# Own rows read through a register, own and output tiles in spare homes, expert numbers in eights, and 22 products without a reader

### Which function is being tuned?

```python
def second_block(x, ...):
    h_res = jnp.concatenate([meta, x], axis=1)          # 16 + 256 rows
    hn = _rmsnorm(h_res, norm_mix[layer])
    z = hn @ w_in[layer]
    mq, mk, mv, mo, mi, mf, fq, fk, fv, ff = jnp.split(z, splits, axis=-1)
    qk = jax.nn.silu(_causal_dwconv(jnp.concatenate([mq, mk], axis=-1), conv_qk[layer]))
    ...                                                  # y_m, y_f: the two kinds of heads
    h_res = h_res + jnp.concatenate([y_m, y_f], axis=-1) @ w_out[layer]
    h_res = h_res[:, N_META:]
    h_res = h_res + _peer(_rmsnorm(h_res, norm_ffn[layer]), peer_query[layer], ...)

def block(xb):                                           # inside _peer, 8 heads, top 16 of 128 x 128
    qh = (xb @ w_query).astype(jnp.float32).reshape(tb, PEER_HEADS, 2, PEER_HALF)
    scores = jnp.einsum('thpc,hpnc->thpn', qh, keys32)
    val, idx = lax.top_k(scores, PEER_TOPK)
    cand = (val[:, :, 0, :, None] + val[:, :, 1, None, :]).reshape(tb, PEER_HEADS, PEER_TOPK * PEER_TOPK)
    ...
    top_s, pos = lax.top_k(cand, PEER_TOPK)
    gate = jax.nn.softmax(top_s, axis=-1).reshape(tb, PEER_HEADS * PEER_TOPK)
    u = u_emb[ids]
    act = jax.nn.gelu(jnp.einsum('ted,td->te', u, xb).astype(jnp.float32), approximate=False)
    w = (gate * act).astype(xb.dtype)
    return jnp.einsum('te,ted->td', w, v_emb[ids])
```

### What does the change do?

The own rows' first index is read into a VectorE register and used as a column offset, in place of the masked sums on GpSimd and VectorE. The five own tiles q0 to q3 and fq0 come to the five early homes outside the ring, and the query tiles that had those homes come when fq0 has been used; two more query tiles go to `xT`, and two output tiles to `xsn` and `xgain`. The query product works on unscaled rows, and the row's scale is applied to its result. The expert numbers are handed on in eights. TensorE multiplies the last four gathered tiles and adds the residual, and the copies and stores at the end are divided between VectorE and ScalarE. `hold_clock` issues 22 products in all whose results nobody reads, in groups of 3 to 5 behind real ones. The product of the meta rows moves between the two row tiles of each step.

```diff
-MIX_ORDER = ("in0 in1 in2 in3 in4 q0 q1 in5 q2 q3 in6 fq0 fq1 in7 fq2 fq3 "
-             "in8 og0 in9 og1 in10 og2 in11 og3 in12 in13 in14 in15").split()
+AHEAD_FREE, AHEAD_X, AHEAD_LATE = 5, 2, 6
+AHEAD = AHEAD_FREE + AHEAD_X + AHEAD_LATE
+
+MIX_ORDER = "in0 in1 in2 in3 in4 in5 in6 fq1 in7 fq2 fq3 in8 og0 in9 og1 in10 og2 in11 og3 in12 in13 in14 in15".split()
+OWN_ORDER = "q0 q1 q2 q3 fq0".split()
+OUT_RING = 6
...
     plan["peer_ahead"] = (at, AHEAD)
+    plan["out_ahead"] = (at + AHEAD, KC - OUT_RING)
+    plan["own_ahead"] = (at + AHEAD + KC - OUT_RING, len(OWN_ORDER))
...
+        x_flat = xT[:, :, :].rearrange("p a b -> p (a b)")
+        ahead += [x_flat[:, i * D:(i + 1) * D] for i in range(AHEAD_X)]
         ahead += [arena[:, mix_at + i * D:mix_at + (i + 1) * D] for i in range(4)]
         ahead += [early[:, 0, :], early[:, 1, :]]
         assert len(ahead) == AHEAD
+        own_home = dict(zip(OWN_ORDER, ahead))
+        out_home = [xsn, xgain]
...
+                if n == mixed_at("in8"):
+                    sp.wait_ge(sums_done, 6)
+                    for i, home in enumerate(out_home):
+                        sp.dma_start(home, stream[plan["out_ahead"][0] + i]).then_inc(once_in, 16)
...
+                if label in own_home:
+                    pe.wait_ge(ahead_in, 16 * AHEAD_FREE)
+                    return v3(own_home[label], 512)
...
+            def hold_clock(n):
+
+                for _ in range(n):
+                    nc.tensor.matmul(ps[:, 3, 0:P], ident, ident, start=True, stop=True)
...
+            hold_clock(3)
             pe.wait_ge(y_ok, 1)
             nc.tensor.transpose(ps[:, 6, 0:P], yf, ident).then_inc(yt_done, 1)
+            hold_clock(4)
             pe.wait_ge(y_ok, 2)
             nc.tensor.transpose(ps[:, 4, 0:P], hn, ident).then_inc(yt_done, 1)
-            pe.wait_ge(own_ok, OWN_Y)
+            pe.wait_ge(xn_ok, OWN_Y)
             for c in range(KC):
                 nc.tensor.matmul(ps[c // 2 * OWN:(c // 2 + 1) * OWN, 5, c % 2 * P:(c % 2 + 1) * P], ysel[:, c, :], ident,
                                  start=(c % 2 == 0), stop=False, tile_position=(0, c // 2 * OWN))
             for i, k in enumerate(OUT_ORDER):
-                n = plan["mix_o"][0] + i
                 if i % 4 == 0:
                     pe.wait_ge(y2_ok, i // 4 + 1)
-                w_wait(pe, n)
+                if i < OUT_RING:
+                    n = plan["mix_o"][0] + i
+                    w_wait(pe, n)
+                    w = ring[:, n % RING, :]
+                else:
+                    pe.wait_ge(once_in, 48 + 16 * (KC - OUT_RING))
+                    w = out_home[i - OUT_RING]
                 for s in range(HPC):
-                    last = nc.tensor.matmul(strip(5, s, QUARTER), v3(y2T, OWN)[:, k, :], ring[:, n % RING, quarter(s)],
+                    last = nc.tensor.matmul(strip(5, s, QUARTER), v3(y2T, OWN)[:, k, :], w[:, quarter(s)],
                                             start=False, stop=(i == KC - 1), tile_position=(0, s * OWN))
-                last.then_inc(tile_done, 1)
-
-
-
-            pe.wait_ge(xsn_ok, 1)
+                if i < OUT_RING:
+                    last.then_inc(tile_done, 1)
+            last.then_inc(pq_done, 1)
+
+
+
             for c in range(KC):
-                last = nc.tensor.transpose(ps[:, 6, c * OWN:(c + 1) * OWN], xsn[0:OWN, c * P:(c + 1) * P], ident[0:OWN, 0:OWN])
+                if c == 0:
+                    hold_clock(5)
+                    pe.wait_ge(res_ok, 1)
+                if c == KC // 2:
+                    pe.wait_ge(own_in, 1)
+                last = nc.tensor.transpose(ps[:, 6, c * OWN:(c + 1) * OWN], x_own[0:OWN, c * P:(c + 1) * P], ident[0:OWN, 0:OWN])
             last.then_inc(yt_done, 1)
+            hold_clock(3)
             pe.wait_ge(y2_ok, 3)
             xpv, qhv = v3(x_pT, OWN), v3(qhT, P)
...
+                if k == 5:
+                    pe.wait_ge(xsn_ok, 1)
+                    nc.tensor.matmul(ps[:, 2, 0:1], con("spread")[0:OWN, :], colw[0:OWN, PRSTD:PRSTD + 1], start=True, stop=True).then_inc(pq_done, 1)
             last.then_inc(pq_done, 1)
-            pe.wait_ge(qrow_ok, 3)
+            hold_clock(4)
+            pe.wait_ge(qrow_ok, PROW)
             for m in range(4):
                 last = nc.tensor.transpose(ps[:, 1, m * P:(m + 1) * P], prow[:, m * P:(m + 1) * P], ident)
             last.then_inc(qt_done, 1)
             pe.wait_ge(late_in, 48)
-            pe.wait_ge(qrow_ok, 4)
...
-            pe.wait_ge(used, 4 * PK)
             pe.wait_ge(r_ok, 10)
-            for a in range(2):
+            for s in range(HPC):
+                nc.tensor.matmul(strip(3, s, QUARTER), ident[0:OWN, 0:OWN], x_own[0:OWN, quarter(s)], start=True, stop=False,
+                                 tile_position=(0, s * OWN))
+
+            def fold(a):
+
                 for s in range(HPC):
-                    last = nc.tensor.matmul(strip(3, s, QUARTER), con("fold"), accv[:, a, quarter(s)], start=(a == 0), stop=(a == 1),
-                                            tile_position=(0, s * OWN))
+                    nc.tensor.matmul(strip(3, s, QUARTER), con("fold"), accv[:, a, quarter(s)], start=False, stop=False, tile_position=(0, s * OWN))
+
+            foldv = v3(qhT, OWN)
+            pe.wait_ge(fin_ok, 1)
+            for i in range(PE_LAST):
+                n = 4 * PK - PE_LAST + i
+                pe.wait_ge(rows_in[n % GRING], 16 * (n // GRING + 1))
+                for s in range(HPC):
+                    last = nc.tensor.matmul(strip(3, s, QUARTER), foldv[:, i, :], gathered[:, n % GRING, quarter(s)], start=False,
+                                            stop=(i == PE_LAST - 1), tile_position=(0, s * OWN))
+                if i == PE_LAST - 2:
+                    pe.wait_ge(used, 4 * PK - PE_LAST)
+                    fold(0)
+                    fold(1)
             last.then_inc(fold_done, 1)
...
+            act.wait_ge(pq_done, OUT_DONE)
+            for s in range(2, HPC):
+                last = nc.scalar.activation(x_own[0:OWN, quarter(s)], strip(5, s, QUARTER), ACT.Copy)
+            last.then_inc(own_in, 1)
+            act.wait_ge(own_in, 1)
...
+            act.wait_ge(fold_done, 1)
+            for s in range(2, HPC):
+                last = nc.scalar.activation(x_rep[0:OWN, quarter(s)], strip(3, s, QUARTER), ACT.Copy)
+            last.then_inc(own_in, 1)
+            act.wait_ge(own_in, 2)
+            act.dma_start(out[:, 512:1024], x_rep[0:OWN, 512:1024]).then_inc(out_sem, 16)
...
+                pool.dma_start(ahead[i], stream[plan["own_ahead"][0] + i]).then_inc(ahead_in, 16)
+            pool.wait_ge(xn_ok, OWN_X)
+            pool.wait_ge(small_done, GH + 3)
+            pool.wait_ge(ahead_in, 16 * AHEAD_FREE)
+            for i in range(AHEAD_FREE, AHEAD_FREE + AHEAD_X):
                 pool.dma_start(ahead[i], stream[n_tiles + i]).then_inc(ahead_in, 16)
...
-            blocks = xT[:, :, :].rearrange("p c (b o) -> p c b o", o=OWN)
-            chosen = picked.rearrange("p (c b o) -> p c b o", c=KC, o=OWN)
-            plink(nc.gpsimd.tensor_tensor(chosen, blocks, bcast(sel.unsqueeze(1).unsqueeze(3), KC, NCORE, OWN), ALU.mult))
-            plink(nc.gpsimd.tensor_tensor(chosen[:, :, 0:4], chosen[:, :, 0:4], chosen[:, :, 4:8], ALU.add))
-            plink(nc.gpsimd.tensor_tensor(chosen[:, :, 0:2], chosen[:, :, 0:2], chosen[:, :, 2:4], ALU.add))
...
-            plink(nc.gpsimd.tensor_tensor(xo[:, :, 0:CONVP], few[:, :, 0, :], few[:, :, 1, :], ALU.add))
-            plink(nc.gpsimd.tensor_tensor(xo[:, :, CONVP:OWNC], ysel, bcast(gfg2[:, :].unsqueeze(2), KC, OWN), ALU.mult))
-            plink(nc.gpsimd.tensor_tensor(xo[:, :, 0:CONVP], xo[:, :, 0:CONVP], bcast(gfg2[:, :].unsqueeze(2), KC, CONVP), ALU.mult))
...
+            pool.wait_ge(pq_done, FQ0_DONE)
+            for i in range(AHEAD_FREE):
+                pool.dma_start(ahead[i], stream[n_tiles + i]).then_inc(ahead_in, 16)
             pool.wait_ge(og_ok, 1)
-            plink(nc.gpsimd.tensor_tensor(og, og, par("g_m"), ALU.mult))
+            nc.gpsimd.tensor_tensor(og, og, par("g_m"), ALU.mult).then_inc(og_g_ok, 1)
             pool.wait_ge(tile_done, at("mix_in", 15) + 1)
-            for i in range(AHEAD_FREE, AHEAD):
+            for i in range(AHEAD_FREE + AHEAD_X, AHEAD):
                 pool.dma_start(ahead[i], stream[n_tiles + i]).then_inc(ahead_in, 16)
 
             for n in range(4 * PK):
-                if n < 2 * PK and n % PK == 0:
-                    pool.wait_ge(ids_ok, n // PK + 1)
+                if n < 2 * PK and n % 8 == 0:
+                    pool.wait_ge(ids_ok, n // 8 + 1)
                 if n >= GRING:
                     pool.wait_ge(used, n - GRING + 1)
...
+            first_own = nc.vector.value_load(owt[0:1, oplan["first"][0]:oplan["first"][0] + 1].bitcast(I32), min_val=0, max_val=SEQ - OWN)
...
+            own_cols = bass.ds(first_own + (META - CONVP), OWNC)
```

(108 more changed lines are left out.)

122 lines of the change are left out of this document (47 added, 75 removed).

### What did one profiled run look like?

One profiled execution on the slowest core, in us unless ns is written; L12 is line 12 of the kernel. 1 busy time (PEld: TensorE's weight loads), 2 busy tenths in 40 slices (PEclk: granted clock), 3 DMA queues, 4 the chain that ended last, 5 costly groups with the idle time before them and its releaser, 6 DMA issues.

```text
span 955.9 us, 16263 instructions; the slowest of 8 cores (949.1 to 955.9 us)
## 1 busy us (share of the span) xinstructions
PE 781.7 (82%) x6570; PEld 700.9 (73%) x6570; DVE 689.8 (72%) x1178; ACT 476.0 (50%) x814; POOL 120.2 (13%) x131
## 2 busy tenths in 40 slices
PE   4999999999999999999999999999987994500000
PEld 3877699999999998768899999999976653100000
DVE  3695468877878889954547888888876653587677
ACT  4565457655556667974647655555643432100000
POOL 0000000000000006200000000000051001077760
PEclk9999999999999999998999999999999998755555
DMA  8552255555555554253037555555566437189994
GB/s 267 186 187 100 67 175 175 180 191 184 188 188 183 192 170 141 89 160 105 1 104 240 179 190 186 186 189 182 194 202 210 185 135 257 55 275 327 316 336 157
DMA packets 48314, 172.85 MB, mean 181 GB/s; under 512 B 5520, under 2 KB 6928, under 8 KB 47984
## 3 DMA queue, kind: packets, MB, share of 16 engines
q1 hardware_dynamic: 36672, 129.93, 40.6%
q0 software_dynamic: 10800, 39.33, 12.7%
q10 hardware_dynamic: 768, 2.57, 1.1%
HBM read 170.62 MB, written 0.13 MB: 179 GB/s over the span
## 4 chain that ended last, share of the span: by engine, by line
PE 70%; DVE 9%; POOL 8%; DMA 6%; issue 4%; ACT 3%; POOLq 0%; DVEq 0%; SPq 0%; ACTq 0%
PE ps L583 10%; PE ps L585 10%; PE ps L584 9%; POOL arena L1932 7%; PE ps L613 6%; PE ps L611 6%; PE ps L612 6%; PE ps L1319 3%; PE ps L823 2%; DMA arena<-peer_v,ids 2%; DVE ring_lo L568 2%; DMA early<-stream 2%; DMA ring<-stream 2%; PE ps L630 1%; PE ps L1071 1%
## 5 line engine op out<-in xcount | busy, mean ns | idle before, releaser
L583 PE MATMUL ps<-ffn_x_hi,ffn_hi 128*128 128x256 f32 x672 | 188.6, 281 | 0.0
L585 PE MATMUL ps<-ffn_x_hi,ring_lo 128*128 128x256 f32 x672 | 188.3, 280 | 0.0
L584 PE MATMUL ps<-ffn_x_lo,ffn_hi 128*128 128x256 f32 x672 | 187.2, 279 | 0.0
L568 DVE TENSOR_TENSOR ring_lo<-ring,ffn_hi 128x1024 fp32r<-128x1024 f32 x132 | 160.2, 1217 | 3.3 <-ACT ffn_hi L561 3.1
L561 ACT ACTIVATE ffn_hi<-ring 128x1024 fp32r<-128x1024 f32 x132 | 138.9, 1055 | 36.0 <-PE ps L613 29.9
L583 PEld LDWEIGHTS ps<-ffn_x_hi,ffn_hi 128*128 128x128 f32 x672 | 126.0, 188 | 0.1
L584 PEld LDWEIGHTS ps<-ffn_x_lo,ffn_hi 128*128 128x128 f32 x672 | 126.0, 187 | 0.0
L585 PEld LDWEIGHTS ps<-ffn_x_hi,ring_lo 128*128 128x128 f32 x672 | 125.8, 187 | 0.0
L1415 PE MATMUL ps<-xT,cst 128*32 128x256 f32 x16 | 1.9, 634 | 122.0 <-DVE xT L2658 122.0
L613 PE MATMUL ps<-hT_hi,ring_lo 128*128 128x256 f32 x352 | 98.9, 281 | 0.0
L612 PE MATMUL ps<-hT_lo,ffn_hi 128*128 128x256 f32 x352 | 98.6, 280 | 0.0
(11 more groups left out here) (592 smaller groups left out, 1983.1 us busy)
## 6 DMA issues: line engine op xcount, KB each, us to landing
ring<-stream SPq DMA_DIRECT2D x241, 512.0 KB, 3.5
arena<-stream POOLq DMA_DIRECT2D x8, 512.0 KB, 9.2
prm<-params SPq DMA_DIRECT2D x1, 1060.0 KB, 14.5
xT<-x_in ACTq DMA_DIRECT2D x2, 512.0 KB, 8.8
arena<-keys ACTq DMA_DIRECT2D x1, 1024.0 KB, 9.9
early<-stream POOLq DMA_DIRECT2D x2, 512.0 KB, 17.4
cst<-consts SPq DMA_DIRECT2D x1, 969.0 KB, 17.6
arena<-arena SPq DMA_DIRECT2D x4, 128.0 KB, 2.4
```

The costliest lines, as they stand in the source:

```text
L568: nc.vector.tensor_tensor(ring_lo[:, n % RING, :], ring[:, n % RING, :], W_HI[name][tile % HI].bitcast(F32), ALU.subtract).then_inc(lo_ok, 1)
L583: nc.tensor.matmul(ps[:, bank, 0:width], w_hi[:, c, :], x_hi[:, c, :], start=(c == 0), stop=False)
L584: nc.tensor.matmul(ps[:, bank, 0:width], w_hi[:, c, :], x_lo[:, c, :], start=False, stop=False)
L585: last = nc.tensor.matmul(ps[:, bank, 0:width], w_lo[:, c, :], x_hi[:, c, :], start=False, stop=(c == KC - 1))
```

### How long did it take before?

| | |
|---|---|
| time, median of 3 runs | 958.89 us (958.64 to 961.4) |
| profiled execution: its own time, and the span of its slowest core | 957.81 us, 955.9 us |
| busy, share of the span | TensorE 82%, VectorE 72%, ScalarE 50%, GpSimd 13% |
| TensorE on the mixer's columns and rows | 703.7 to 791.7 us |
| GpSimd issues the six late query tiles | from 792.18 us |
| 32 output-projection products end, 64 query products begin and end | 806.9, 813.6, 822.3 us |
| first 16 expert numbers ready, first gather issued | 835.5, 835.8 us |
| last gather issued, last one landed | 926.4, 948.7 us |

### What did the forecast say?

Bounds in turn: mixer hand-overs of own rows and weight tiles, query-tile transfer, VectorE choosing first experts, expert-row gather. 3 + 4 + 6.6 + 1 + 2.7 + 3 = 20.3 us, kept nearly whole: 939 us, range 931 to 947.

### What happened to the run time?

Run time went down by 1.2%.

The changed kernel takes 948.25 us (median of 4 runs, 944.19 to 951.41) where the kernel before takes 958.76 us in the same comparison. The ratio is 0.9883, with a 95% interval of 0.9852 to 0.9914. It is faster by 10.5 us, and not by the 20 us that were forecast. The profiled execution took 951.41 us, and its slowest core 949.6 us. Ratios are always to the kernel before on the same chip.

What follows compares the result with a forecast made beforehand.

Steps and rivals of the forecast that it cites:

- The added transfers in the mixer: Mixer: own tiles leave the ring, so the chain's 6.28 us ring-tile wait mostly goes; two tiles fetched there reduce this: 4 us.
- strongest way to miss: Mixer: new transfers delay ring tiles on a stretch already waiting for them; part of a slower case, about 962 us, chance 0.02.
- The two others that it named beside it: Same slower case, about 962 us, chance 0.02: the register read stalls VectorE, and the filler products delay real products.
- The selection taken off GpSimd: Mixer's last low part: 3.61 us where its neighbours take 0.47, on the chain; about 3 us go.
- The rest of the first stage: Mixer, up to the first row product: the 6.28 us wait for a ring tile mostly goes, 4 us net.
- Query tiles: Wait before the query product, 18.61 us: nine tiles left to move instead of 13, at 1.65 us each, gain 6.6 us.
- Fillers: Products behind the query tiles' wait: filler products may lift the granted clock of 0.65, gain 1 us.
- Expert numbers in eights: Between first search among candidates and first gather: eight numbers handed on instead of sixteen; about 2.7 of 6.1 us go.
- The tail: After the gather: 1.29 us VectorE and 1.98 TensorE become one tile's product, 2 us; split copies and store, 1 more.
- The gather kept its length: Gather of expert rows: it keeps its bytes and so its length, no gain.

### Why was the prediction right in direction and missed the size?

**The main cause of the measured outcome.** The change makes the kernel 10.5 us faster, because the stretch from the last low part of the mixer's input to the first row product became shorter (11.7 us), with own rows read through a register and own tiles out of the ring, and the stages behind the mixer became shorter too (6.5 us net over four). This part of the account is read from traces; no run left those edits out one by one. It is not 20 us faster, mainly because the five query tiles that it sends for when the own tile fq0 has been used share the DMA engines with a tile that TensorE needs. The mixer's input tile in10 takes 9.3 us to land in the ring, TensorE idles for 6.3 us, and then works at the lower of its two clock levels for some steps. The mixer's row products, which begin with in8, take 51.9 us where they took 43.8 us. With those five transfers alone sent for later they took 45.4 us, and the kernel 944.7 us, where other variants on the same chip took 951.0 to 953.8 us; its ratio to the kernel before was 0.9818 where the changed kernel's is 0.9883. The second shortfall is the query tiles' wait, which became 2.7 us shorter and not 6.6 us.

**The added transfers in the mixer: the step that failed.** The prediction took 4 us as the gain from the ring tile's wait of 6.28 us, and counted only "two tiles now fetched in the same stretch" against it. The gain came: TensorE's 4.9 us of idle time behind that wait, which was for the input tile in8, are gone on core 0. But the change adds nine transfers between the mixer's columns and rows: two to `xT`, two output tiles, and the five query tiles whose homes the own tiles hold until fq0 is used. The row products behind were given no term at all, and they lost 8.1 us. Sending only the five query tiles 28 us later gave 6.5 of these back. Moving the two output tiles alone changed nothing (in10 took 9.7 us to land). Moving all nine gave 45.7 us of row products, no better than moving the five. The order of instructions does not explain it either: with VectorE's copy put ahead of its work on in10, the row products took 51.5 us beside 52.3 us, as TensorE then waited for ScalarE's part of the next input tile, in11, which was 12.9 us under way. What the last 1.6 us, from 43.8 to 45.4 us, come from was not tried. The prediction had named new transfers that delay ring tiles as its strongest way to miss; that mechanism came true, and was left out of the sum. The two others that it named beside it did not show: the stage with the register read became shorter, and the fillers delay nothing that can be seen.

**Clock.** The granted clock was 1.00 up to 744 us, 0.55 from 744 to 748 us while TensorE had nothing to do, and 0.50 in the next 4 us. The six row products behind the idle time took 2.56 us where the same six take 1.59 us later, and the 16 meta products 1.84 us against 0.99 us. The kernel before pays something like it behind its own idle time of 4.9 us: its clock was 0.70 from 740 to 744 us and 0.87 from 744 to 748 us. The prediction had no such term for the mixer.

**The selection taken off GpSimd: right.** The last low part of the split took 0.48 us, where it had taken 3.61 us beside this GpSimd instruction of the kernel before:

```profile
699.56 3.76 POOL L1898 TENSOR_TENSOR arena<-xT,owt 128x2048 f32<-128x2048 f32 x1 [0.68 <-DVE xT L472]
```

The forecast of 3 us held. The Trainium skill, in SBUF — State Buffer, section "SBUF: two separate sides", says that a GpSimd instruction that reads SBUF and a VectorE instruction with two SBUF inputs exclude each other on a shared port pair for a whole instruction. By that rule the VectorE instruction waits for GpSimd's to end and then runs. The trace agrees in so far as VectorE's ended at 703.60 us, just behind GpSimd's at 703.32 us; the 0.28 us between them are less than the 0.47 us that its neighbours take, so an exact lock is not shown.

The rest of the first stage gave 8.6 us, twice the 4 us forecast. By the trace of core 0 most of it lies where the wait for in8 stood: from the end of the products with the own tile q3 to the first row product it took 17.2 us and takes 9.1 us. In the kernel before in8 took q3's slot in the ring, and was sent for at 731.94 us, when q3 had been used; in the changed kernel q3 has no slot there. That the five own tiles' new homes did it was not tried alone.

**Query tiles: right mechanism, wrong size.** Four fewer tiles to move after the mixer's last input tile were to give 6.6 us, at 1.65 us each; they gave 2.7 us. The quotient divided the whole wait by all 13 tiles. But the query product begins when the six tiles in GpSimd's queue are there, and the ring's last tiles are sent for late and land behind its start. In the kernel before, 5.7 tiles of 512 KB went through SyncE's queue in that wait (median of the cores) and 1.3 behind it; in the changed kernel 3.0 and none. These are the rows of core 2, from GpSimd's sending for its six tiles to the first query product, before and after (packets, MB, share of the time of the DMA engines):

```profile
q1 hardware_dynamic: 804, 2.96, 47.9%
```

```profile
q1 hardware_dynamic: 432, 1.57, 24.4%
```

So the wait lost 2.7 tiles and not four, and these cost 1.0 us each. With the two output tiles back in the ring, 5.0 tiles went through that queue and the wait was 20.6 us; the two more cost 1.2 to 1.4 us each. Nine tiles in 17.8 us would be 2.0 us each, so part of the wait does not go with the number of tiles; what that part is was not tried.

**Fillers: no gain where it was forecast.** The products behind the query tiles' wait were to win 1 us by a higher clock. They took 9.1 us where they took 8.6 us before (8.6 and 8.9 us core by core). TensorE waited from 801 to 808 us with nothing to do, and the granted clock was 0.50 from 803 us on. Without the fillers it was 0.50 from 806 to 810 us as well. Without them the output product took 4.9 to 5.4 us on five of the eight cores, where it takes 3.7 us on all eight with them, and the ratio of times, 0.9896 beside 0.9883, can't be told apart.

**Expert numbers in eights: right.** The stage before the first gather became 2.5 us shorter; 2.7 us were forecast. The gain lies where it was placed: from the first search among candidates to the first gather it was 6.1 us on core 0 and is 3.2 us.

**The tail: right in kind, too large.** The gather kept its length, as was said: 109.2 us before and 109.4 us after, from the first issue to the last packet (medians of the cores). From the last packet to the end it was 7.6 us and is 5.8 us, a gain of 1.8 us where 3 us were forecast. On core 0 the last tile lands while TensorE folds VectorE's sums at the lower clock (1.66 us), so the fold stayed on the path. With the fold put one tile earlier, 5.2 us were left behind the last packet, within the 5.1 to 5.9 us of the variants that did not touch it.

### What carries over to other kernels?

When a transfer is moved to an earlier home, ask when that home comes free, who else then sends for something into it, and what is needed in those microseconds. A ring tile that is sent for only when its slot comes free has no reserve, so 2.5 MB of tiles that nobody needs for 70 us cost 6.5 us there and nothing that can be seen 28 us later. And the price of a tile in a wait is not the wait divided by the tiles under way: look first at which of them ends it, and at how many have landed by then.

### What did the runs show of the hardware that had not been expected?

A tile that TensorE waited for got no precedence over tiles that nobody needed for 70 us. In the DMA queues of the changed kernel from 730 to 752 us, SyncE's queue is q1 and GpSimd's q0 (packets, MB, share of the time of the DMA engines):

```profile
q1 hardware_dynamic: 875, 3.18, 46.0%
q0 software_dynamic: 710, 2.60, 37.8%
```

The ring's tiles took 11.7 us from issue to landing there (median), and 5.4 us in the same window with the five transfers moved. The Trainium skill, in DMA: Bandwidth & Descriptors, section "Queues, rings and completion order", says that each DMA engine serves the queues it has work for in turn, a packet at a time. The trace agrees in so far as both queues moved in that window.

The idle time had a second price that was not in the sum: 6.3 us without work were followed by some 2.4 us more in the row products at the lower clock (2.56 + 1.84 + 2.18 us for three groups that take 1.59 + 0.99 + 1.59 us later).
